# Expert passes of a mixture of experts: the cut between the short and the long pass moved from 64 to 32 tokens

**Trace summary.** How to read it: one execution, slowest core, us unless ns; L and a number is a source line. 1 busy time by engine, 2 the same in 40 slices (tenths; PEclk the granted TensorE clock), 3 DMA queues, 4 the chain that set the end, 5 groups by cost and what they waited for, 6 DMA issues and landing times.

```text
span 1312.0 us, 17783 instructions
## 1 busy us (share of the span) xinstructions
PE 1166.4 (89%) x6180; PEld 512.2 (39%) x6181; DVE 408.6 (31%) x881; ACT 202.7 (15%) x427; POOL 63.2 (5%) x63
## 2 busy tenths in 40 slices
PE   4977895999999999999999898888898889999985
PEld 2765473343333344433333332223333234333332
DVE  4699726221222121222222222222222222122212
ACT  2354434000111010010110101011110100011001
POOL 0265300000000000000000000000000000000000
PEclk9888897999999999999999999999999999999998
DMA  8962961887999997699999999999999999999930
GB/s 323 293 263 92 341 269 49 339 303 267 418 417 418 417 373 250 242 382 419 418 418 418 418 418 418 417 417 417 417 418 418 418 418 418 363 414 418 418 156 32
DMA packets 100487, 457.31 MB, mean 349 GB/s; under 512 B 8249, under 2 KB 28849, under 8 KB 63568
## 3 DMA queue, kind: packets, MB, share of 16 engines
q1 hardware_dynamic: 100320, 456.48, 87.8%
q10 hardware_dynamic: 144, 0.52, 0.1%
HBM read 455.93 MB, written 1.05 MB: 348 GB/s over the span
## 4 chain that ended last, share of the span: by engine, by line
PE 57%; DMA 13%; DVE 13%; SPq 11%; issue 4%; ACT 1%; ACTq 0%; DVEq 0%
PE bank L1146 29%; PE bank L1169 16%; DMA ring<-in_exp_w 11%; SPq L289 10%; DVE scratch L668 3%; DVE arena L668 3%; PE bank L1124 2%; PE bank L1059 2%; DMA ring<-in_ada_w 2%; DVE scratch L843 2%; PE bank L1122 1%; PE bank L1156 1%; PE bank L1112 1%; PE bank L1136 1%; DVE act L853 1%
## 5 line engine op out<-in xcount | busy, mean ns | idle before, releaser
L1146 PE MATMUL bank<-ring,xg 128*64 128x512 f32 (+1 forms) x2112 | 544.7, 597 | 18.9 <-DMA ring<-in_exp_w 18.8
L1146 PEld LDWEIGHTS bank<-ring,xg 128*64 128x64 f32 (+1 forms) x2112 | 182.7, 145 | 358.9 <-issue 292.9
L1169 PE MATMUL bank<-ring,actT 128*64 128x512 f32 (+1 forms) x1056 | 273.4, 600 | 6.8 <-ACT actT L529 6.8
L522 ACT ACTIVATE act<-scratch 128x256 f32<-128x256 f32 (+1 forms) x66 | 29.7, 449 | 880.2 <-DVE scratch L843 880.2
L1169 PEld LDWEIGHTS bank<-ring,actT 128*64 128x64 f32 (+1 forms) x1056 | 95.7, 147 | 163.5 <-issue 160.0
L843 DVE TENSOR_SCALAR scratch<-bank 128x256 f32<-128x256 f32 (+1 forms) x66 | 30.3, 460 | 365.2 <-PE bank L1146 365.2
L833 DVE SCALAR_TENSOR_TENSOR acc<-bank,gate,acc 128x512 f32<-128x512 f32 x136 | 93.2, 744 | 106.2 <-PE bank L1124 89.7
L862 DVE TENSOR_TENSOR ysb<-bank,g2half 128x512 f32<-128x512 f32 x28 | 19.4, 692 | 226.2 <-PE bank L1169 226.2
L1112 PEld LDWEIGHTS bank<-onehot_bf,arena 128*128 128x128 bf16 x1584 | 55.6, 99 | 26.4 <-issue 26.4
L1156 PE MATMUL bank<-ident,act 128*128 128x128 f32 x152 | 28.9, 309 | 37.1 <-DVE act L853 32.3
L1016 PE MATMUL bank<-hT,ring 128*128 128x256 f32 x256 | 60.8, 399 | 1.1 <-DVE hT L644 1.1
(11 more groups left out here) (187 smaller groups left out, 583.4 us busy)
## 6 DMA issues: line engine op xcount, KB each, us to landing
ring<-in_exp_w SPq DMA_DIRECT2D x396, 1024.0 KB, 17.8
ring<-in_ada_w SPq DMA_DIRECT2D x24, 1024.0 KB, 11.2
ring<-in_conf_pw_w SPq DMA_DIRECT2D x12, 1024.0 KB, 11.5
acc<-in_x SPq DMA_DIRECT2D x1, 1024.0 KB, 4.9
out<-acc SPq DMA_DIRECT2D x2, 512.0 KB, 2.7
g2full<-in_ada_b SPq DMA_DIRECT2D x1, 512.0 KB, 7.7
xT<-in_final_norm_g ACTq DMA_DIRECT2D x1, 512.0 KB, 3.6
b1f<-in_exp_b SPq DMA_DIRECT2D x1, 256.0 KB, 8.5
```

The source lines that it names most:

```text
L1146: ins = mm(dst, xg[:, b, k, 0:m], wk[:, n * F + h * H:n * F + (h + 1) * H], start=False, stop=(k == KT - 1))
L1169: ins = mm(dst, lhsT, wk[:, f % 2 * D + r * H:f % 2 * D + (r + 1) * H], start=(f == 0), stop=(f == KT - 1))
```

**Starting point.**

- median of 3 runs: 1311.94 us (1311.59 to 1313.15)
- span of the profiled execution: 1312.0 us
- TensorE (PE) busy: 1166.4 us, 89%
- VectorE (DVE) busy: 408.6 us, 31%
- ScalarE (ACT) busy: 202.7 us, 15%
- moved by DMA: 457.31 MB, mean 349 GB/s
- transfers of expert weights: 396 x 1024 KB, median 17.8 us from issue to landing
- first and last up projection record: 228.7 us and 1273.1 us

**Reference program.**

```python
logits = (hf @ router_w + router_b).astype(jnp.float32)
top_val, top_idx = lax.top_k(logits, TOP_K)          # TOP_K = 4, 256 tokens, 32 experts
gate = jax.nn.softmax(top_val, axis=-1)
...
gu = xk @ w1[e] + b1[e]                              # xk: the tokens of expert e; w1[e]: 1024 x 2048
g_lin, u_lin = gu[:, :D_FF], gu[:, D_FF:]
g_lin = jnp.minimum(g_lin, SWIGLU_LIMIT)
u_lin = jnp.clip(u_lin, -SWIGLU_LIMIT, SWIGLU_LIMIT)
act = (u_lin + 1) * (g_lin * jax.nn.sigmoid(SWIGLU_ALPHA * g_lin))
return act @ w2[e] + b2[e]                           # w2[e]: 1024 x 1024
```

**Patch.**

`NARROW = 64` becomes `SMALL = 32`. The flag of an expert is now set above 32 tokens, so the wide version serves every expert above 32. The other version holds 32 tokens: the up projection is cut into four column groups of 32 partitions with 256 output columns each (eight matmuls per w1 tile instead of four), and in the down projection even and odd rows of the contraction go to separate column groups (`sides`), whose sum the scatter makes, since the one-hot columns repeat every 32. The elementwise steps of the small version work on half the columns.

```diff
-NARROW = 64
+SMALL = 32
...
+        def parts(m):
+            return 2 if m == WIDE else P // m
+        def span(m):
+            return D // parts(m)
+        def up_to(m, n, r):
+            return bank[2 * r + n][:, :] if m == WIDE else bank[n][m * r:m * r + m, 0:span(m)]
...
-            def sigmoids(i2, w):
-                c = H if w else H // 2
+            def sigmoids(i2, m):
+                c = 4 * m
...
-            def actT_out(i2, w):
-                q = 4 if w else 2
+            def actT_out(i2, m):
+                q = KT * m // WIDE // 2
...
-            step(v.tensor_scalar(wide[:, 1:E + 1], counts, float(NARROW), None, ALU.is_gt))
+            step(v.tensor_scalar(wide[:, 1:E + 1], counts, float(SMALL), None, ALU.is_gt))
...
-            def up(i, b, w, ks):
+            def up(i, b, m, ks):
                 for k in ks:
                     wk = arrived(i, k)
                     for n in range(2):
-                        for h in range(2):
-                            m, dst = (WIDE, bank[2 * h + n][:, :]) if w else (NARROW, bank[n][64 * h:64 * h + 64, :])
-                            ins = mm(dst, xg[:, b, k, 0:m], wk[:, n * F + h * H:n * F + (h + 1) * H],
+                        for r in range(parts(m)):
+                            at = n * F + r * span(m)
+                            ins = mm(up_to(m, n, r), xg[:, b, k, 0:m], wk[:, at:at + span(m)],
                                      start=False, stop=(k == KT - 1))
...
-            def down(i, i2, w):
-                q = 4 if w else 2
+            def down(i, i2, m):
+                q = KT * m // WIDE // 2
...
+                    at = f // (2 * q) * m
+                    sides = 2 if m == SMALL else 1
+                    row = m * (f % sides)
                     for r in range(2):
-                        if w:
-                            dst, lhsT = bank[2 + r][:, :], actT[:, f, :]
-                        else:
-                            dst, lhsT = bank[2][64 * r:64 * r + 64, :], actT[:, f % 4, 64 * (f // 4):64 * (f // 4) + 64]
-                        ins = mm(dst, lhsT, wk[:, f % 2 * D + r * H:f % 2 * D + (r + 1) * H],
-                                 start=(f == 0), stop=(f == KT - 1))
+                        dst = bank[2 + r][:, :] if m == WIDE else bank[2][64 * r + row:64 * r + row + m, :]
+                        ins = mm(dst, actT[:, f % (2 * q), at:at + m], wk[:, f % 2 * D + r * H:f % 2 * D + (r + 1) * H],
+                                 start=(f < sides), stop=(f >= KT - sides))
```

More of the change, by code:

```diff
@@ L131, in build_trunk @@
         pick = sb("pick", [P, 2, P])
-        iota_n = sb("iota_n", [P, 2, NARROW])
+        iota_n = sb("iota_n", [P, P // SMALL, SMALL])
         iota_w = sb("iota_w", [P, 2, WIDE])
@@ L226, in either @@
             with eng.If(is_wide > 0):
-                emit(True)
+                emit(WIDE)
             with eng.Else():
-                emit(False)
+                emit(SMALL)
+        def parts(m):
[4 more added lines that the diff above has]
+            return bank[2 * r + n][:, :] if m == WIDE else bank[n][m * r:m * r + m, 0:span(m)]
         @block.sync
@@ L331, in _ @@
                       allow_small_or_imprecise_dtypes=True).then_inc(s_const, 1)
-            pool.iota(iota_n[:, :, :], pattern=[[0, 2], [1, NARROW]], base=0, channel_multiplier=0,
+            pool.iota(iota_n[:, :, :], pattern=[[0, P // SMALL], [1, SMALL]], base=0, channel_multiplier=0,
                       allow_small_or_imprecise_dtypes=True).then_inc(s_const, 1)
@@ L501, in _, with xg_out @@
                              accum_out=psum4[:, t:t + 1]).then_inc(s_prob, 1)
-            def xg_out(cnt, b, w):
+            def xg_out(cnt, b, m):
                 a.wait_ge(xg_done, cnt)
-                if w:
+                if m == WIDE:
                     a.activation(xg[:, b, 0:4, :], bank[4][:, :].rearrange("p (k s) -> p k s", k=4), ACT.Copy)
@@ L509, in xg_out @@
                 else:
-                    a.activation(xg[:, b, :, 0:NARROW], bank[4][:, :].rearrange("p (k s) -> p k s", k=KT),
+                    a.activation(xg[:, b, :, 0:m], bank[4][:, 0:KT * m].rearrange("p (k s) -> p k s", k=KT),
                                  ACT.Copy).then_inc(xg_ready, 1)
@@ L534, in item @@
                 i, i2 = it * UNROLL, it * (2 * UNROLL) + 2 * j
-                either(a, ws[j + 1], lambda w: sigmoids(i2, w))
-                either(a, ws[j + 2], lambda w: xg_out(i + (j + 2), 1 - j, w))
+                either(a, ws[j + 1], lambda m: sigmoids(i2, m))
+                either(a, ws[j + 2], lambda m: xg_out(i + (j + 2), 1 - j, m))
                 oT_out(i + (j + 2), 1 - j)
-                either(a, ws[j + 1], lambda w: actT_out(i2, w))
+                either(a, ws[j + 1], lambda m: actT_out(i2, m))
             a.wait_ge(s_tab, 1)
@@ L542, in _ @@
             oT_out(1, 0)
-            either(a, w0, lambda w: xg_out(1, 0, w))
+            either(a, w0, lambda m: xg_out(1, 0, m))
             with a.Fori(0, E // UNROLL) as it:
@@ L552, in _ @@
                         oT_out(i + (E + 1), 0)
-                        xg_out(i + (E + 1), 0, True)
-                    sigmoids(i * 2 + 2 * E, True)
-                    actT_out(i * 2 + 2 * E, True)
+                        xg_out(i + (E + 1), 0, WIDE)
+                    sigmoids(i * 2 + 2 * E, WIDE)
+                    actT_out(i * 2 + 2 * E, WIDE)
             for t in range(TT):
@@ L782, in _, with select @@
             v.wait_ge(s_tab, 1)
-            def select(i, b, w, second=0):
-                iota = iota_w[:, second, :] if w else iota_n[:, :, :].rearrange("p a s -> p (a s)")
-                m = WIDE if w else NARROW
+            def select(i, b, m, second=0):
+                iota = iota_w[:, second, :] if m == WIDE else iota_n[:, :, :].rearrange("p a s -> p (a s)")
                 for t in range(TT):
@@ L797, in _ @@
             w0 = v.value_load(wide[0:1, 1:2], min_val=0, max_val=1)
-            either(v, w0, lambda w: select(0, 0, w))
+            either(v, w0, lambda m: select(0, 0, m))
             low(1)
@@ L836, in accumulate, with activations @@
                 ins.then_inc(acc_done, 1)
-            def activations(i2, w):
-                c = H if w else H // 2
+            def activations(i2, m):
+                c = 4 * m
                 for h in range(2):
-                    g_ps, u_ps = (bank[2 * h + n][:, :] if w else bank[n][:, h * c:(h + 1) * c] for n in range(2))
+                    g_ps, u_ps = (bank[2 * h + n][:, :] if m == WIDE else bank[n][:, h * c:(h + 1) * c] for n in range(2))
                     v.tensor_scalar(g_lim[h][:, 0:c], g_ps, LIMIT, None, ALU.min).then_inc(g_clamped, 1)
@@ L854, in activations, with y_out @@
                                     ALU.mult).then_inc(act_ready, 1)
-            def y_out(w):
-                if w:
+            def y_out(m):
+                if m == WIDE:
                     v.tensor_tensor(ysb[:, 0, :], bank[2][:, :], g2full[:, 0:H], ALU.mult)
@@ L866, in item, with select_next @@
                 ch = it * (UNROLL * NCH) + (CH_EXP + NCH * j)
-                def select_next(w):
+                def select_next(m):
                     v.wait_ge(used, ch - 4)
-                    select(i + (j + 1), 1 - j, w)
+                    select(i + (j + 1), 1 - j, m)
                 either(v, ws[j + 2], select_next)
@@ L874, in item, with middle @@
                     accumulate(i2, i + j, t)
-                def middle(w):
+                def middle(m):
                     v.wait_ge(used, ch + KT)
-                    activations(i2, w)
+                    activations(i2, m)
                     v.wait_ge(used, ch + NCH)
-                    y_out(w)
+                    y_out(m)
                 either(v, ws[j + 1], middle)
@@ L910, in _ @@
                     with v.If(i > 0):
-                        select(e, 0, True, second=1)
+                        select(e, 0, WIDE, second=1)
                     v.wait_ge(used, i * NCH + (CH_EXP + E * NCH + KT))
-                    activations(i * 2 + 2 * E, True)
+                    activations(i * 2 + 2 * E, WIDE)
                     v.wait_ge(used, i * NCH + (CH_EXP + E * NCH + NCH))
-                    y_out(True)
+                    y_out(WIDE)
                     for t in range(TT):
@@ L1103, in turn_onehot, with gather @@
                 ins.then_inc(oT_done, 1)
-            def gather(b, w):
-                m = WIDE if w else NARROW
+            def gather(b, m):
                 per = 512 // m
@@ L1115, in gather, with scatter @@
                 ins.then_inc(xg_done, 1)
-            def scatter(b, w):
+            def scatter(b, m):
                 for t in range(TT):
                     for r in range(2):
-                        if w:
+                        if m == WIDE:
                             ins = mm(S_PS[t][r][:, :], onehotT[:, b, t, :], ysb[:, r, :], start=True, stop=True)
@@ L1130, in arrived, with up_bias @@
```

(41 more changed lines are left out.)

**Effect.** The edit cost 5.0% of the run time.

The changed kernel took 1379.55 us (median of 4 runs, 1375.42 to 1381.08) against 1312.55 us before (4 runs): a ratio of 1.050, 95% interval 1.048 to 1.051. It is 67 us slower; 1331 us had been forecast, and the range ended at 1376 us.

What follows compares the result with a forecast made beforehand. Transfers were taken to bind narrow passes, TensorE to bind after wide ones. Stalls of 7 us per wide pass, about 85 us against 65 before, added 20 us: 1331 us, range 1282 to 1376 us.

Steps and rivals of the forecast that it cites:

- sign: Whole kernel: slower, 1331 us forecast; chances faster 0.31, the same 0.04, slower 0.65.
- what bounds the kernel, and what a small pass costs: Expert stage: transfers (30 us an expert) bind narrow passes, TensorE after a wide pass; small pass about 16 us, wide 51.
- Four column groups: Already in the conditioning projection: 130 ns per record against 221 in the narrow down projection, so the small pass falls.
- the number of wide passes: Expert loop: 11 or 12 experts above 32 tokens, so seven more passes of 51 us.
- the small pass is worth something only as recovery: Expert passes: worth nothing alone against 30 us of transfers, only a faster recovery after wide passes, 14 us per expert.
- The way to a faster kernel that the prediction named: Only four or five experts between 33 and 64, standing apart: stalls about 35 us, kernel 1282 us; faster had chance 0.31.
- 7 us of stall per wide pass: Ring at wide passes: neighbouring ones overflow it, 7 us of stall each, about 85 us against 65 before, so +20 us.
- the load as fitting on average: All 32 experts: TensorE about 915 us beside 963 us of transfers, so the average fits.
- pass lengths with neighbours: Expert passes: every wide pass priced at 51 us and every small one at about 16 us.

**Why the prediction was wrong in size and right in sign.**

**The main cause.** Lowering the cut to 32 tokens sends seven more experts of the loop through the wide pass, which takes 51 to 55 us where the transfers of an expert take 30.1 us, and six of the eleven wide passes stand among the last twelve experts. There TensorE needs 431 us for 361 us of transfers, as a run of the same passes with half of every weight transfer left out showed, and those passes took 438 us, 62.6 us more than before, where the whole kernel lost 67 us. With the same small pass and the cut put back to 64 (four wide passes in the loop) the kernel took 1275.2 us; with eleven wide passes spread evenly 1294.4 us; with the eleven where the data put them 1379.5 us. Of the 104 us between first and last, the number, spread evenly, accounts for 19 us and the place for 85 us.

**Right: what bounds the kernel, and what a small pass costs.** The prediction read the transfers (30 us an expert) as the limit wherever narrow passes ran, and TensorE as the limit after a wide one, and put the small pass at 16 us and the wide one at 51 us. With the transfers halved, small passes between small ones took 15.7 to 16.9 us, and a wide pass after a small one 51.2 to 53.4 us. Four column groups do run at once: the down projection's record took 78.1/672 = 116 ns with the transfers halved, 467 ns in the wide pass (179.5/384), a ratio of 4.0. The Trainium skill ("TensorE: Matmul & The Clock Gate", section "Why this matters for your kernels") gives 2.38 times for three such groups; this trace shows more per group, and it decides here.

**Right: the number of wide passes.** From a mean of 32 tokens and four experts above 64 it had estimated 11 or 12 experts above 32; there are 11. No working stood behind the estimate, so its closeness is partly luck.

**Right: the small pass is worth something only as recovery.** With the cut left at 64 it gained 38 us. The way to a faster kernel that the prediction named (four or five experts with 33 to 64 tokens, standing apart, 1282 us) was not what the data held: there are seven, and experts 2, 22 and 23 stand next to other wide ones.

**Wrong, the main step: 7 us of stall per wide pass.** The prediction took the load as fitting on average (915 us of TensorE beside 963 us of transfers) and knew nothing of the places of the wide passes, and so charged 7 us to each, the extra one included, 85 us in all against 65 us before: +20 us. Over experts 1 to 31 the loop lost 50.5 us to the ring before and 125.3 us after: +75 us, 11.4 us for each wide pass. Spread evenly as many passes lost 41.5 us, 3.8 us each, and the four that are left with the cut at 64 lost 22.7 us, 5.7 us each. The charge is thus no property of a wide pass; it depends on where the wide passes stand. TensorE alone needs 934.6 us for experts 1 to 31 and the transfers alone 933.7 us, as balanced as can be, and together they took 1059 us. In experts 1 to 19 TensorE had 69 us to spare (503 against 572 us), and nothing of it could be carried to experts 20 to 31, since TensorE cannot work ahead of weights that have not come: in experts 17 to 19 it had caught up with the transfers again, and the last of these passes took 30.1 us. A deeper ring would not have changed that. An estimate from these numbers: even with buffers for every expert, experts 1 to 31 would take 572 + 431 = 1003 us, or 30 us less if a whole expert lay in the ring at their start. The depth of the ring, one expert or 30 us of transfers, bears on the 48 us that experts 1 to 19 took beyond their 572 us of transfers (620.6 us), where light passes follow the wide ones. No run changed the depth of the ring. The places could not be read from the trace before, so a wider range was due.

**Wrong, smaller: pass lengths with neighbours.** The prediction priced every wide pass at 51 us and every small one at 16 us. With the transfers halved, a small pass between small ones took 15.7 to 16.9 us and a wide one between small ones 52.2 to 53.4 us; over the loop the averages were 17.7 and 52.9 us. By the prediction's prices experts 1 to 31 need 11 x 51 + 20 x 16 = 881 us of TensorE, by the measurement 934.6 us, so the room of about 50 us under the transfers that it counted on was not there. Within a pass TensorE also scatters the expert before and gathers the one after, and those steps have the neighbour's width. The chain of waits of the changed kernel shows a small pass between two wide ones (start us, us, what):

```profile
1127.42 3.63 PE bank L1132 x8
1131.05 5.32 PE bank L1155 x96
1136.37 2.80 PE bank L1122 x48
1141.35 3.74 PE bank L1178 x32
```

and the timeline of the kernel with halved transfers one between small ones (start us, us, instruction):

```profile
570.87 1.36 PE L1122 MATMUL bank<-onehot_bf,arena 128*128 128x32 bf16 x48
...
573.73 3.72 PE L1178 MATMUL bank<-ring,actT 128*32 128x512 f32 x32 [0.34 <-ACT actT L541]
```

The gather takes 2.80 instead of 1.36 us and the scatter 3.63 instead of 2.0 us, which is 3 of the almost 4 us by which the small pass grows, from about 16 to 19.7 us; a wide pass after a wide one took 54.7 to 55.5 us in the changed kernel. For the last twelve passes the lengths of the prediction give 6 x 51 + 6 x 16 = 402 us, TensorE's need as measured is 431 us. As TensorE is the limit there, the lengths are worth some 29 us in these passes, by this estimate; no run changed the lengths alone, so how the 48.5 us between 1331 and 1379.5 us divide between lengths and places stays open.

**What to carry to other kernels.**

Where a stream of weights feeds the compute through a ring, compare the two loads stretch by stretch and in order, not over the whole loop: two loads of 934 us each took 1059 us together. What the transfers bring during a heavy pass beyond its need helps the light passes behind it, as far as the ring reaches, here 30 us. Spare time of the compute ahead of a heavy stretch cannot be used at all, so light work first and heavy work last should be a poor order; no run reversed the order. A faster short path is worth what it recovers after a long one, and moving the cut between the paths has its own price; here the faster pass alone gained 38 us and the lower cut that came with it cost 104 us, so the two should be timed apart. If the load depends on data, ask where in the order the heavy items fall as well as how many there are.

**What the runs showed of the hardware that was not expected.**

The granted clock falls when TensorE waits often for weights. With narrow passes it stayed at 1.00 through the stretches that the transfers bounded; with small passes, which keep TensorE busy 19 to 21 us of 30, it averaged 0.77 to 0.89 in the changed kernel, a mix of its two levels, 1.2 and 2.4 GHz. It is the waits and not the shape of the small pass: with the transfers halved, the same small passes ran without waits for weights at 1.00 (stretch of that run: length, PE busy, clock, DMA share, GB/s):

```profile
560.00:590.00 30.00, 27.77 (x442) 1.00 1.03 390
```

The sixteen records of one w1 tile show both levels, 1.07 us at the upper, 1.94 us at the lower and 1.60 us with the change between them, in the kernel with the small pass and the cut at 64 (timeline of TensorE, start us, us, instruction, idle before):

```profile
727.89 1.07 PE L1155 MATMUL bank<-ring,xg 128*32 128x256 f32 x16 [0.98 <-DMA ring<-in_exp_w]
730.38 1.60 PE L1155 MATMUL bank<-ring,xg 128*32 128x256 f32 x16 [1.42 <-DMA ring<-in_exp_w]
732.88 1.94 PE L1155 MATMUL bank<-ring,xg 128*32 128x256 f32 x16 [0.90 <-DMA ring<-in_exp_w]
```

In those stretches it costs nothing, as a tile comes only every 2.5 us and the transfers still run at 418 GB/s. It costs where a wide pass follows. In the kernel with spread wide passes, the first 16 records of expert 16 took 9.00 us, against 7.03 us at full clock in the changed kernel. Stretches (length, PE busy, clock, DMA share, GB/s) and timeline of the spread kernel:

```profile
711.00:722.00 11.00, 9.34 (x18) 0.69 1.01 419
722.00:730.00 8.00, 8.00 (x23) 1.00 1.01 416
```

```profile
708.96 1.06 PE L1179 MATMUL bank<-ring,actT 128*32 128x512 f32 x8 [1.32 <-DMA ring<-in_exp_w]
712.66 1.88 PE L1147 MATMUL bank<-b1s,bias_of 96*128 96x512 bf16 x4 [2.63 <-issue]
714.33 9.00 PE L1156 MATMUL bank<-ring,xg 128*128 128x512 f32 x16
```

The down projection can start low again after the wait for the activations (0.70 from 745 to 755 us in the same kernel). Wide passes took 598.1 us in sum there, 588.4 us in the changed kernel and 581.5 us with halved transfers, where a wait for weights never came before one; part of those 7 to 17 us is the clock, and how large a part was not measured by itself. In the changed kernel 5 of the 7 us lie in one pass, that of expert 20, which followed small passes that had waited: 58.5 us instead of 53.4 us, with 9.34 us for its first 16 records. The Trainium skill ("TensorE: Matmul & The Clock Gate", section "HAM oscillation — how this bites in real kernels") describes a loop in which each tile's compute is shorter than the wait for the next transfer, so that the clock falls again at every tile. The rows above agree in that the clock falls where short tiles alternate with waits; they differ in that it did not fall at every tile, since the work of one tile took 1.07 us in one place and 1.94 us in another.
